# Projections of a hybrid decoder layer: order of the weight splits, three products on another engine, key norms one tile earlier

## The edit

In each turn both halves of the split now stand right behind the copy or shift of the tile and ahead of the `beside` work; they are for the tile three ahead. The sigmoids of `gd` stand ahead of the split in turn `k2`. The products `ex`, `a_neg` and `k_neg` (2048 columns each) go from VectorE to GpSimd. The sums of the squared keys go from behind tile `r2` to behind tile `r1` on TensorE, their square root from turn `kv1` to turn `r1` on ScalarE, and the reciprocal from turn `r3` to `r2` on VectorE. The exponentials are grouped anew, one turn for each array.

```diff
--- before.py
+++ after.py
@@ -716,7 +716,7 @@
                 pe.wait_ge(tw_ready, 1)
                 pe.wait_ge(mix_done, NPL)
                 lora_pairs(0)
-            if name == "r2":
+            if name == "r1":
 
                 pe.wait_ge(a_ready, RT)
                 pe.wait_ge(kk2_ready, RT)
@@ -1212,9 +1212,6 @@
         def beside(name):
 
             if name == "k2":
-                act.wait_ge(mix_done, S_AT["gd1"] + 1)
-                act.activation(sg[:, 0], sg[:, 0], ACT.Sigmoid).then_inc(sg_ready, 1)
-                act.activation(sg[0:32, 1], sg[0:32, 1], ACT.Sigmoid).then_inc(sg_ready, 1)
                 act.wait_ge(lo_ready, KT // 2)
                 act.wait_ge(lo_pool_ready, KT // 2)
                 lora_out(0)
@@ -1225,24 +1222,22 @@
                 for j in range(RT):
                     act.activation(kk2[:, j], key[:, j], ACT.Square, scale=k.vec("rw_k_k", j)).then_inc(kk2_ready, 1)
             if name == "r1":
-
+                act.wait_ge(g_done, 1)
+                act.activation(k.g[:, :, :], own_view(0), ACT.Copy).then_inc(g_out, 1)
+                act.wait_ge(kk2_done, 1)
+                act.activation(kk_rows, whole(4), ACT.Sqrt).then_inc(norm_ready, 1)
+            if name == "kv0":
                 act.wait_ge(L_ready, RT)
                 act.activation(ea[:, 0:2], L[:, 0:2], ACT.Exp, scale=-RATE)
-            if name == "kv0":
                 act.activation(ea[:, 2:4], L[:, 2:4], ACT.Exp, scale=-RATE).then_inc(ea_ready, 1)
+            if name == "r2":
                 act.wait_ge(ex_in, 1)
                 act.wait_ge(ea_ready, 1)
                 act.activation(L[:, 0:2], L[:, 0:2], ACT.Exp, scale=RATE)
-            if name == "r2":
                 act.activation(L[:, 2:4], L[:, 2:4], ACT.Exp, scale=RATE).then_inc(neg_ready, 1)
+            if name == "kv1":
                 act.activation(ex[:, 0:2], ex[:, 0:2], ACT.Exp, scale=-RATE)
-            if name == "kv1":
                 act.activation(ex[:, 2:4], ex[:, 2:4], ACT.Exp, scale=-RATE).then_inc(ex_ready, 1)
-                act.wait_ge(kk2_done, 1)
-                act.activation(kk_rows, whole(4), ACT.Sqrt).then_inc(norm_ready, 1)
-            if name == "r1":
-                act.wait_ge(g_done, 1)
-                act.activation(k.g[:, :, :], own_view(0), ACT.Copy).then_inc(g_out, 1)
             if name == "q1":
 
                 act.wait_ge(kt_ready, 1)
@@ -1259,8 +1254,6 @@
         for n, name in enumerate(TILES):
             if name in PLAIN:
                 continue
-            if n > NPL:
-                split_hi(n + NPART - 1)
             act.wait_ge(tile_done, n + 1)
             out, m = whole(bank_of(name), slice(0, tile_m(name))), tile_m(name)
             if name not in shifted:
@@ -1273,6 +1266,11 @@
                     act.wait_ge(mu_ready, 1)
                 now = out[:, 1:C + 1] if is_own(name) else out
                 act.activation(tile_dst[name][0:m], now, ACT.Copy, scale=own_part[0:m, tile_mu[name]:tile_mu[name] + 1]).then_inc(out_ready, 1)
+            if name == "k2":
+                act.wait_ge(mix_done, S_AT["gd1"] + 1)
+                act.activation(sg[:, 0], sg[:, 0], ACT.Sigmoid).then_inc(sg_ready, 1)
+                act.activation(sg[0:32, 1], sg[0:32, 1], ACT.Sigmoid).then_inc(sg_ready, 1)
+            split_hi(n + NPART)
             beside(name)
 
         act.activation(small[:, 32:33], k.eps[:, 0:1], ACT.Sqrt)
@@ -1463,9 +1461,6 @@
                     dve.tensor_tensor_scan(L[:, j], k.const("chunk_start")[:, 0:WIN], lw[:, j], 0.0,
                                            ALU.mult, ALU.add).then_inc(L_ready, 1)
             if name == "k3":
-                dve.wait_ge(L_ready, RT)
-                dve.tensor_tensor(ex[:, :], L[:, :], lw[:, :], ALU.subtract).then_inc(ex_in, 1)
-
                 k_a = k.vecs[:, VEC_AT["rw_k_a"]:VEC_AT["rw_k_a"] + RT]
                 link(dve.tensor_scalar(keep, k_a, -1.0, 1.0, ALU.mult, ALU.add))
                 dve.wait_ge(a_ready, RT)
@@ -1475,9 +1470,6 @@
                 dve.wait_ge(am_ready, RT)
                 dve.tensor_tensor(kp_own[:, :], key[:, :, own], a_mod[:, :, own], ALU.mult).then_inc(kp_ready, 1)
             if name == "r2":
-                dve.wait_ge(neg_ready, 1)
-                link(dve.tensor_tensor(a_neg[:, :], a[:, :], L[:, :], ALU.mult))
-            if name == "r3":
                 dve.wait_ge(norm_ready, 1)
                 link(dve.tensor_scalar(kk_rows, kk_rows, 1e-12, None, ALU.max))
                 dve.reciprocal(kk_rows, kk_rows).then_inc(inv_ready, 1)
@@ -1507,7 +1499,6 @@
             if name == "kpe":
 
                 dve.wait_ge(kp_ready, 1)
-                dve.tensor_tensor(k_neg[:, :], a_mod[:, :], L[:, :], ALU.mult).then_inc(kn_ready, 1)
                 dve.wait_ge(mix_done, S_AT["r3"] + 1)
                 for j in range(RT):
                     dve.scalar_tensor_tensor(rk[:, j], k.r[:, j], k.vec("rw_r_k", j), kp_own[:, j], ALU.mult, ALU.mult).then_inc(rk_ready, 1)
@@ -1539,10 +1530,9 @@
         for n, name in enumerate(TILES):
             if name in PLAIN:
                 continue
-            if n > NPL:
-                split_lo(n + NPART - 1)
             if name in shifted:
                 token_shift(name)
+            split_lo(n + NPART)
             beside(name)
         dve.wait_ge(rk_done, 1)
         dve.wait_ge(mix_done, len(shifted))
@@ -1776,6 +1766,14 @@
         pool.wait_ge(small_ld, 16)
         pool.tensor_copy(fold_at, fold).then_inc(fold_ready, 1)
 
+        pool.wait_ge(L_ready, RT)
+        pool.tensor_tensor(ex[:, :], L[:, :], lw[:, :], ALU.subtract).then_inc(ex_in, 1)
+        pool.wait_ge(neg_ready, 1)
+        pool.wait_ge(a_ready, RT)
+        link(pool.tensor_tensor(a_neg[:, :], a[:, :], L[:, :], ALU.mult))
+        pool.wait_ge(am_ready, RT)
+        pool.tensor_tensor(k_neg[:, :], a_mod[:, :], L[:, :], ALU.mult).then_inc(kn_ready, 1)
+
         pool.wait_ge(tile_done, NT)
         pool.wait_ge(at_ready, RT)
         pool.wait_ge(kt_ready, 1)
```

## What the kernel has to compute

```python
xn = rms_norm(h, norm1_w)
p = xn @ w_in                                   # D_MODEL 1024, SEQ 512
p_rw, q_down, kv_down, k_pe_raw, g_a, g_b = jnp.split(p, offs, axis=-1)
# in rwkv7_branch
p_mix = p_rw + rw_mu * (p_prev - p_rw)          # token shift
r, k, v, wd, ad, gd = jnp.split(p_mix, offs, axis=-1)
w = -jax.nn.softplus(-(rw_w0 + jnp.tanh(wd) @ rw_w2)) - 0.5
decay = jnp.exp(-jnp.exp(w.astype(jnp.float32)))
a = jax.nn.sigmoid(rw_a0 + ad @ rw_a2)
g = jax.nn.sigmoid(gd) @ rw_g2
kk = (k * rw_k_k).reshape(B, S, RW_HEADS, RW_HEAD_DIM)
kk = kk / jnp.maximum(jnp.linalg.norm(kk, axis=-1, keepdims=True), 1e-12)
k = k * (1.0 + (a - 1.0) * rw_k_a)
# then the scan over tokens, the MLA branch, the output projection
# and the channel mixer, whose expert rows are gathered from HBM
...
```

## The kernel as it stood

| | |
|---|---|
| median of 3 runs | 447.39 us (443.2 to 449.85) |
| profiled execution, its own time | 451.6 us |
| span of that execution, core 0 | 450.2 us |
| TensorE busy / VectorE busy / ScalarE busy / GpSimd busy | 352.2 / 298.7 / 149.6 / 125.8 us |
| split projection tiles (L634), from first to last matmul | 32.6 to 101.2 us |
| TensorE busy in L634 | 50.1 us, 408 matmuls |
| one `split_hi` / `split_lo` of 1024 columns | 1.04 us / 1.22 us |
| one 2048-column product on VectorE (L1467, L1479, L1510) | 2.28 us |
| expert gathers, share of the chain that ended last | 24% |

### Profiler output for the unedited kernel

One profiled execution on the slowest core, in us unless ns is written; L12 is line 12 of the kernel. 1 busy time (PEld: TensorE's weight loads), 2 busy tenths in 40 slices (PEclk: granted clock), 3 DMA queues, 4 the chain that ended last, 5 costly groups with the idle time before them and its releaser, 6 DMA issues.

```text
span 450.2 us, 9386 instructions; the slowest of 8 cores (410.2 to 450.2 us)
## 1 busy us (share of the span) xinstructions
PE 352.2 (78%) x3826; PEld 167.0 (37%) x3826; DVE 298.7 (66%) x649; ACT 149.6 (33%) x330; POOL 125.8 (28%) x144
## 2 busy tenths in 40 slices
PE   6998978989889879877898988704875676576666
PEld 2444533448766455444565633301111111111111
DVE  2688768985684579616655339999995655555554
ACT  4469697433365656521222012221110000000001
POOL 2890000001139534000000006712775433532000
PEclk9999999997799989969999988975998656856667
DMA  6916642308115052449249948999999999999994
GB/s 224 303 56 203 194 119 96 108 33 313 66 44 154 28 194 91 152 137 330 97 137 341 343 135 270 365 363 402 369 392 410 402 382 409 411 408 401 429 417 169
DMA packets 23172, 111.40 MB, mean 247 GB/s; under 512 B 2768, under 2 KB 3152, under 8 KB 15184
## 3 DMA queue, kind: packets, MB, share of 16 engines
q0 software_dynamic: 9504, 67.11, 38.1%
q1 hardware_dynamic: 13200, 43.37, 29.1%
q10 hardware_dynamic: 416, 0.23, 0.2%
HBM read 110.24 MB, written 0.26 MB: 245 GB/s over the span
## 4 chain that ended last, share of the span: by engine, by line
PE 39%; DMA 27%; DVE 19%; ACT 7%; issue 6%; SPq 1%; POOL 0%; DVEq 0%; ACTq 0%
DMA arena<-in_peer_uv_dram,arena 24%; PE ps L775 5%; PE ps L1935 4%; PE ps L634 4%; PE ps L755 2%; DVE arena L1419 2%; PE ps L899 2%; PE ps L912 2%; DMA arena<-in_w_in_dram 2%; PE ps L843 2%; PE ps L922 2%; PE ps L1115 2%; PE ps L1148 2%; PE ps L1887 2%; ACT arena L1168 1%
## 5 line engine op out<-in xcount | busy, mean ns | idle before, releaser
L1935 PE MATMUL ps<-arena 128*64 128x512 f32 x256 | 96.7, 851 | 56.9 <-DVE arena L2075 56.9
L2109 POOL DMA_INDIRECT arena<-in_peer_uv_dram,arena x62 | 65.7, 1060 | 158.7 <-DVE arena L2048 95.5
L2082 DVE CUSTOM_DVE_ANT_0 arena<-arena 128x1024 f32<-128x1024 f32 x64 | 78.4, 1225 | 45.7 <-DMA arena<-in_peer_uv_dram,arena 45.5
L1935 PEld LDWEIGHTS ps<-arena 128*64 128x64 f32 x256 | 18.7, 171 | 135.0 <-issue 134.8
L1787 POOL TENSOR_TENSOR arena<-arena,consts 128x512 f32<-128x512 f32 x20 | 26.1, 1319 | 107.0 <-PE ps L683 75.6
L1978 ACT ACTIVATE arena<-arena 128x1 f32<-128x1 f32 x64 | 13.0, 203 | 126.8 <-DVE arena L2082 126.8
L634 PE MATMUL ps<-arena 128*128 128x65 f16 (+2 forms) x408 | 50.1, 281 | 5.2 <-DVE arena L1419 5.2
L634 PEld LDWEIGHTS ps<-arena 128*128 128x128 f16 (+1 forms) x408 | 25.8, 98 | 32.1 <-issue 7.9
L775 PE MATMUL ps<-arena 64*64 64x64 f32 x1152 | 23.7, 227 | 7.3 <-issue 7.3
L775 PEld LDWEIGHTS ps<-arena 64*64 64x64 f32 x1152 | 20.4, 139 | 22.3 <-issue 18.1
L1419 DVE SCALAR_TENSOR_TENSOR arena<-arena 128x1024 f16<-128x1024 f32 (+1 forms) x18 | 20.8, 1157 | 10.8 <-ACT arena L1168 10.8
(11 more groups left out here) (335 smaller groups left out, 553.2 us busy)
## 6 DMA issues: line engine op xcount, KB each, us to landing
arena<-in_w_in_dram SPq DMA_DIRECT2D x18, 512.0 KB, 5.0
arena<-in_w_gate_dram SPq DMA_DIRECT2D x16, 512.0 KB, 6.1
arena<-in_w_q_dram SPq DMA_DIRECT2D x16, 512.0 KB, 10.6
arena<-in_w_out_dram SPq DMA_DIRECT2D x8, 512.0 KB, 4.7
arena<-in_xT_dram SPq DMA_DIRECT2D x4, 512.0 KB, 6.3
arena<-in_mla_w_o_dram SPq DMA_DIRECT2D x4, 512.0 KB, 5.8
arena<-in_rw_w_o_dram SPq DMA_DIRECT2D x4, 512.0 KB, 8.3
arena<-in_peer_uv_dram,arena POOLq DMA_INDIRECT x66, 34.9
```

The lines of the kernel that those rows point to most:

```text
L1935: last = pe.matmul(ps[HALF[b], 5 + b], weights[:, j % 4], rows[s][:, D + b * T:D + (b + 1) * T], start=False, stop=j == PICKS - 1)
L2082: dve.tensor_tensor_reduce(junk, rows[s][:, 0:D], xrep, 1.0, 0.0, ALU.mult, ALU.add, dots[:, j:j + 1]).then_inc(dot_done, 1)
L2109: pool.indirect_dma_start(rows[s], None, io["peer_uv"], bass.IndirectOffsetOnAxis(ap=index[:, j:j + 1], axis=0)).then_inc(row_ld[s], 16)
```

## Timing with the edit

New time over old: 1.0145, so slower.

The changed kernel takes 454.15 us (median of 10 runs, 449.43 to 458.34) against 448.61 us for the kernel before (10 runs, 443.2 to 459.71): a ratio of 1.0145, 95% interval 1.0091 to 1.0198. Medians here are of all executions, while ratios and their intervals leave out the slow ones, in which the cores of a die run at a lower clock, so that a ratio can differ from the quotient of the medians. The change makes the kernel slower by about 5.5 us, which is under 2% and clear of noise.

What follows compares the result with a forecast made beforehand. TensorE was taken as the bound through the projections, with only its waits to win: -5.7 + 3.5 (squared keys) + 1.0 (LoRA) = -1.2 us, nothing changed behind them. Expected 446.2 us, range 442 to 451.

Steps and rivals of the forecast that it cites:

- GpSimd's products would hide: On GpSimd: three products of about 5.3 us each; their readers come turns later, so 16 us there should hide.
- way to the other side: GpSimd's products slow VectorE's operations beside them, late splits, longer stall at r1: 4 to 5 us lost, 452 us.
- The stall at the squared keys: Behind r1 TensorE needs the squared keys from ScalarE and stands for about 3.5 us before kv0.
- The LoRA delay: The split at 46.22 us comes ahead of the first LoRA outputs; TensorE waits about 1.0 us more than 0.4 us.
- What was to be won: TensorE's waits for splits (5.2 us) and the reciprocal (1.0 us) nearly vanish, 0.5 us left for v0: 5.7 us won.

Runs made afterwards that it cites:

- the best kernel here: Changed kernel with GpSimd's products in 512-column pieces, squared-key sums and root one tile later, turn k2's split behind the first LoRA outputs again: 440.67 us, ratio 0.9855.

## Afterwards

### Why the prediction was wrong

The prediction was 446.2 us, no change that matters, from a sum of -1.2 us: 5.7 won at the waits, 3.5 and 1.0 given back. The kernel took 454.15 us, 5.5 us more than before, outside the range of 442 to 451. All sizes below are of TensorE's time from the first LoRA pair to the first matmul behind the projections, here called the stretch. It took 59.9 us before and 66.4 us after on core 0, 60.0 and 64.5 us on core 4.

**The step that failed is that GpSimd's products would hide.** I priced them (5.3 us each; they took 4.5) and asked only whether their readers come late enough. They do. But a product in progress on GpSimd keeps VectorE's weight split out until it has ended, and TensorE waits for that split. In the changed kernel the split for tile v1 took 5.35 us where it needs 1.22, and TensorE stood idle for 3.18 us, on both cores. On core 0 v1 then took 7.03 us instead of 5.34, with the granted clock at 0.79 over 86 to 94 us: 4.9 us in one place. On core 4 the clock stayed at 1.00 there, and only the wait was paid. This is the main cause of the miss, 4.9 of the 7.7 us on core 0 that lie between the -1.2 us of the sum and the 6.5 us by which the stretch grew. It is shown from both sides:

- The kernel before with nothing but the three products moved lengthens the stretch from 59.9 to 64.2 us (60.0 to 63.8 on core 4). Its time, 1.0069 of that before (0.9996 to 1.0142), agrees but doesn't show it alone.
- The changed kernel with the same products cut into pieces of 512 columns goes from 66.4 to 60.1 us in the stretch (64.5 to 60.1 on core 4), 3.4 and 2.9 us of it in waits and the rest in the clock.

Taking the products off GpSimd again brought less, 2.5 us of the stretch on core 0 and 0.8 on core 4: the split for v1 was short and its wait gone, but the work on VectorE brought a wait of 1.4 us for another split back.

I had named this way to the other side as a slowing of VectorE's operations, with 452 us for it, and put a chance of 0.03 on a time over 2% slower. It isn't a slowing but a wait for the rest of an instruction, and so its price goes by the length of GpSimd's instruction, not by VectorE's. The way named would also have made the stall at the squares longer, and it didn't.

The Trainium skill, page "SBUF — State Buffer", section "Who interferes with whom", says that a DVE instruction with two SBUF inputs contends with a GpSimd instruction that reads SBUF; its section "SBUF: two separate sides" says that whichever starts first has the shared port pair for its whole instruction, and the other is blocked. The trace agrees on both: the split has two SBUF inputs and ended 1.08 us behind the product; the reciprocal, with one, kept its 3.35 us beside it (scalar operations with one input were held all the same, see the last section). By that rule the pieces help because they bound the wait: the longest split beside them took 2.09 us.

**The stall at the squared keys was right**: forecast about 3.5 us, measured 3.52 us. It was in the sum, and it is as large as the wait ahead of v1. It isn't free-standing, though. With the norms put back behind r2 it went, and TensorE waited 8.0 us for the reciprocal instead (5.0 us with the products off GpSimd as well), because the regrouped exponentials stand ahead of the root and a split ahead of the reciprocal. With the sums one tile later, behind kv0, and the products in pieces, both waits were gone.

**The LoRA delay was right in its wait and short in its cost.** The second LoRA pairs waited 1.3 us instead of 0.4, as forecast. But on core 0 the granted clock then fell to 0.50 from 47 to 51 us (1.00 before), the pairs took 3.7 us instead of 1.9, and the two tiles behind them 7.2 instead of 6.3: 2.7 us that were in no term of mine. This part varies: with the products in pieces the same wait left the clock at 1.00. What decides it is not shown.

**What was to be won was won, nearly.** Apart from v1 the waits for splits fell from 5.2 to 0.8 us and that for the reciprocal from 1.0 to none; I had forecast 5.7 us and it was 5.4. No run has the new order of the splits by itself. As part of a kernel with products in pieces, sums behind kv0 and one split behind the LoRA outputs it paid: the stretch took 55.5 us and the kernel 0.9855 (0.9711 to 0.9999) of the time before.

The sum as it should have been, core 0: -5.4 won, +3.5 at the squares, +3.2 and +1.7 at v1, +0.9 and +2.7 at the LoRA pairs makes +6.6 us; the stretch grew by 66.4 - 59.9 = 6.5 us. It is a sum of rounded readings that leaves out a new wait of 0.5 us ahead of the g products (L740). Taken the other way, TensorE's waits in the stretch grew by 2.7 us (6.6 to 9.3) and its busy time, by the lower clock, by 3.9 (53.1 to 57.1). On core 4 they grew by 2.0 and 2.5 us, the stretch by 4.5 us. There the lower clock came behind the squares, where four tiles took 13.7 us instead of 12.0, and in part behind the LoRA wait, where the pairs took 3.2 us instead of 1.9, but not at v1. The medians of the kernel differ by 5.5 us, between the two. What the rest of the kernel adds or takes isn't shown, as it varies by more than that from one trace to the next (338.8 to 351.5 us).

### What to carry to other kernels

Before work is moved from VectorE to GpSimd, list the VectorE instructions that will run beside it, those with two inputs in SBUF and the f32 scalar operations, and ask which of them another engine waits for. The price of a collision is the rest of GpSimd's instruction, so one long instruction is the worst form. Short pieces of the same work bound the price but aren't free: in the best kernel here they still made VectorE late by about 3 us and left a wait of 1.8 us. A wait of the engine that bounds the stage can cost more than itself, as the time behind it may run at the lower clock; that part belongs in the range, since the same wait did and didn't bring it. And a chain such as sums, root and reciprocal moves as a whole: where it is put must be checked at both ends, at the engine that makes its input and at the one that waits for its result.

### What the runs showed of the hardware

- GpSimd and VectorE block each other per instruction, in the order in which they come. With two 2048-column products of GpSimd queued one behind the other (4.53 us each), the waiting split always got in between: in the kernel before with the products moved, splits of 1.22 and 0.43 us took 3.77 and 4.45 us, and the second product took 5.38 us.
- The pieces' gaps are enough for it. Splits of 1.22 us took 1.2 to 2.1 us beside linked pieces of 1.27 us; GpSimd's busy time for the three products rose from 13.6 to 19.0 us.
- It isn't only instructions with two full inputs: a VectorE scalar operation with one input of 4 columns (0.16 us before) took 3.57 us beside the whole `ex` and 1.23 us beside its pieces, and the four of `a_mod` 2.94 us beside one piece and 3.90 us beside more of them (1.92 before). The four products L1481 of `kk`, one input in PSUM, kept 2.71 us beside GpSimd's pieces.
- The same wait doesn't always bring the lower clock. After the wait of 3.18 us ahead of v1 the tile took 7.03 us on core 0 (granted clock 0.79 from 86 to 94 us) and 5.34 on core 4 (1.00). After the 3.52 us ahead of the squares, in the same execution, four tiles took 12.0 us on core 0 and 13.7 on core 4. After waits of 0.8 us a tile kept 5.34 us. After 1.3 us behind matmuls of 64 columns the clock was 0.50, its level of 1.2 GHz, in the changed kernel from 47 to 51 us, and 1.00 in the kernel with the pieces.
